# A hybrid decoder block on eight cores: retention head by head in chunks of 114, with the other half of the sequence carried by normed tokens times keys

## What was changed

Retention is computed for 1026 tokens as nine chunks of 114, by single heads, feature-major where the old one was token-major. For the other 1024 tokens no values are projected. Their keys are (`key`: token-major, 32 products of 16 x 256 columns), decayed and rotated (`kp`), and multiplied with the normed but not modulated tokens `xh` (`mt`: 16 x 2 products of 8 x 512 columns); VectorE adds shift1 times the sum of the keys (`ks`). That gives MT, 2048 x 1024 for all heads. A head's starting state is then MT times its value slab (`s0`, 16 products of 256 columns). The state stays in bank 3 and grows there (`kv`), with decay folded into the values (`vdec`) and into the group norm (`dd`, `dd2`); ScalarE copies it out before each chunk. Group norm is two chunks at a time, its root as Ln and Exp on ScalarE, its output written by ScalarE; the norm's gain and the gate are applied behind the transpose (`zt`). Keys of the own tokens are transposed and copied (`kt`); scores are masked (`sc`).

The start is a new list `start_plan`: two x tiles per three w_ada slabs, ten tiles by their end, six more between the key products; three x buffers instead of four. The 25 steps of a head (`ret_side`) are woven between the quarters of the following products: those of an even head between the odd head's values and gates, those of an odd head between the next group's q, k and gates, those of head 7 between `pair_main(0)`. cos and sin are fetched once. The result leaves by head; VectorE's `retbuf` steps and SP wait for it before the second pair of the attention. Slabs of a group of two heads go in the order q, k, g even, two w_ada, v even, v odd, g odd, two w_ada; a v slab is freed by `s0`.

The core of the diff (scheduling, products and waits; buffers, constants and the removed lines of the old stage are left out):

```diff
-        for rg in range(4):
-            ring("w_in", 12 + rg, 0, NKC)
-            ring("w_in", 16 + rg, 0, NKC)
-            for h in (2 * rg, 2 * rg + 1):
-                ring("w_in", 20 + h, 0, NKC)
-                ring("w_in", 28 + h, 0, NKC)
-                for s in later[2 * h:2 * h + 2]:
-                    ring(*s)
+        for j in range(4):
+            loads.append((("w_in", 16 + j, 0, NKC), ring_n % 4, 1))
+            ring_n += 1
+        for r in range(4):
+            ring("w_in", 12 + r, 0, NKC)
+            ring("w_in", 16 + r, 0, NKC)
+            for s in (28 + 2 * r, 20 + 2 * r, 21 + 2 * r, 29 + 2 * r):
+                ring("w_in", s, 0, NKC)
+                if s >= 28:
+                    n = 4 * r + (s % 2) * 2
+                    ring(*later[n])
...
+        start_plan = []
+        for j in range(16):
+            start_plan.append(("mod1", j))
+            if (2 * (j + 1)) // 3 > (2 * j) // 3 and j < 12:
+                start_plan.append(("tp", (2 * (j + 1)) // 3 - 1))
+            if j in (13, 15):
+                start_plan.append(("tp", 8 + (j - 13) // 2))
+        n = 10
+        for j in range(4):
+            for tt in range(8):
+                start_plan.append(("key", j, tt))
+                if tt % 4 == 3 and n < 16:
+                    start_plan.append(("tp", n))
+                    n += 1
+        start_plan += [("ks", u) for u in range(2)] + [("mt", i, u) for i in range(16) for u in range(2)]
...
+        def ret_main(kind, h):
+            items = {"q": [(kind, h, 0, p) for p in range(3)], "k": [(kind, h, 0, p) for p in range(3)],
+                     "g": [(kind, h, a, p) for a in range(2) for p in range(3)],
+                     "v": [(kind, h, 0, c) for c in range(9)]}[kind]
+            return [("rp", it, q) for it in items for q in range(4)]
+
+        def ret_side(h):
+            out = [("kt", h, 0), ("sc", h, 0), ("kt", h, 1), ("kv", h, 0), ("sc", h, 1), ("kv", h, 1), ("kt", h, 2),
+                   ("kv", h, 2), ("sc", h, 2), ("y", h, 0), ("kv", h, 3), ("kv", h, 4), ("y", h, 1), ("kv", h, 5),
+                   ("kv", h, 6), ("zt", h, 0, 0), ("y", h, 2), ("zt", h, 0, 1), ("kv", h, 7), ("y", h, 3),
+                   ("zt", h, 1, 0), ("zt", h, 1, 1), ("y", h, 4), ("zt", h, 2, 0), ("zt", h, 2, 1)]
+            return out
...
+        att_plan = []
+        for r in range(4):
+            a = [e for kind in "qk" for h in (2 * r, 2 * r + 1) for e in ret_main(kind, h)]
+            a += ret_main("g", 2 * r)
+            att_plan += woven(a, ret_side(2 * r - 1)) if r else a
+            att_plan += [("mod", 4 * r), ("mod", 4 * r + 1)]
+            att_plan += ret_main("v", 2 * r) + [("s0", 2 * r)]
+            b = ret_main("v", 2 * r + 1) + ret_main("g", 2 * r + 1)
+            att_plan += woven(b, ret_side(2 * r)) + [("s0", 2 * r + 1)]
+            att_plan += [("mod", 4 * r + 2), ("mod", 4 * r + 3)]
+        att_plan += [("retbuf", 0)] + woven(pair_main(0), ret_side(7)) + [("retbuf", 1)]
...
+            for e in start_plan:
+                if e[0] == "mod1":
+                    j = e[1]
+                    mod_columns(None, None, ("mod", j), ada((1, 0)[j % 2], j // 2))
+                elif e[0] == "tp":
+                    transposes(1, e[1], xh[:, e[1], :] if e[1] < 8 else xn[e[1] % 2], 128)
+                elif e[0] == "key":
+                    _, j, tt = e
+                    sl = place[loads[where["w_in", 16 + j, 0, NKC, 1]][1]]
+                    pe.wait_ge(*E.on("slab", where["w_in", 16 + j, 0, NKC, 1]))
+                    if (j, tt) == (0, 0):
+                        pe.wait_ge(*E.on("hTo", 15))
+                    ps = product(None, *e)
...
+                    _, i_, u = e
+                    ps = product(None, *e)
+                    for tt in range(8):
+                        i = pe.matmul(ps, xh[:, tt, i_ * 128:(i_ + 1) * 128], kp[:, tt, u * 512:(u + 1) * 512],
+                                      start=tt == 0, stop=tt == 7)
+                    i.then_inc(*E.up("pe_key", "full", *e))
...
+            def ret_product(it, q):
+                kind, h, a, p = it
+                s = ("w_in", {"q": 12 + h // 2, "k": 16 + h // 2, "v": 20 + h, "g": 28 + h}[kind], 0, NKC)
+                sl = slab_of(*s)
+                if q == 0:
+                    need_slab(*s)
+                    product(main_no[it] % 3, "rp", *it)
+                    if it == ("q", 0, 0, 0):
...
+                    for kc in range(NKC):
+                        i = pe.matmul(ps[:, 0:256], MT[:, kc, h * 128:(h + 1) * 128], sl[:, kc, :],
+                                      start=kc == 0, stop=kc == NKC - 1)
+                    i.then_inc(*E.up("pe_ret", "full", *e))
+                    E.also("slabfree", where[s])
...
+                elif e[0] == "kv":
+                    c = e[2]
+
+                    pe.wait_ge(*E.on("Sb", h, c))
+                    pe.wait_ge(*E.on("ktok", h, c // 3))
+                    pe.wait_ge(*E.on("vtok", h, c))
+                    pe.matmul(psb[3][:, 0:256], ktok[0:114, c, :], vv2[h % 2][0:114, c, :], start=False, stop=True,
+                              skip_group_check=True).then_inc(*E.up("pe_ret", "full", *e))
...
+                    dv.tensor_tensor(kra, kd, cosb, ALU.mult)._wait_ge(*E.prev()).then_inc(*E.up("dve_key"))
+                    dv.tensor_tensor(krb, kd[:, :, ::-1, :], sinb, ALU.mult)._wait_ge(*E.prev()).then_inc(
+                        *E.up("dve_key", "kdfree", n))
+                    dv.tensor_tensor(kp[:, tt, j * 256:(j + 1) * 256], kra.rearrange("p a b c -> p (a b c)"),
+                                     krb.rearrange("p a b c -> p (a b c)"), ALU.add)._wait_ge(*E.prev()).then_inc(
+                        *E.up("dve_key", "kp", j, tt))
...
+                    dv.scalar_tensor_tensor(MT[:, i, u * 512:(u + 1) * 512], kb[:, u * 512:(u + 1) * 512],
+                                            B1c[:, i:i + 1], mtt[n % 2], ALU.mult, ALU.add)._wait_ge(
+                        *E.prev()).then_inc(*E.up("dve_key", "mttfree", n))
...
+            def rotary(it):
+                kind, h, _, p = it
+                c0, w = parts[p]
+                ps = read("rp", *it)
+                dst = (qT if kind == "q" else kT)[h % 3][:, c0:c0 + w]
+                if it == ("q", 0, 0, 0):
+                    dv.wait_ge(*E.on("rotS"))
+                dv.tensor_tensor(ra, ps[:, 0:w], rotS[:, 0, c0:c0 + w], ALU.mult)._wait_ge(*E.prev()).then_inc(
+                    *E.up("dve_ret"))
+                dv.tensor_tensor(rb[0:64, :], ps[64:128, 0:w], rotS[64:128, 1, c0:c0 + w], ALU.mult
+                                 )._wait_ge(*E.prev()).then_inc(*E.up("dve_ret"))
+                dv.tensor_tensor(rb[64:128, :], ps[0:64, 0:w], rotS[0:64, 1, c0:c0 + w], ALU.mult
+                                 )._wait_ge(*E.prev()).then_inc(*E.up("dve_ret", "free", "rp", *it))
+                dv.tensor_tensor(dst, ra, rb, ALU.add)._wait_ge(*E.prev()).then_inc(
+                    *E.up("dve_ret", "rotated", kind, h, p))
...
+                    for u in range(n):
+                        dv.bn_stats(bnst[0:114, u, :], ps[0:114, u * 256:(u + 1) * 256])._wait_ge(*E.prev()).then_inc(
+                            *E.up("dve_ret"))
+                        dv.bn_aggr(bnmv[0:114, 2 * o + u, :], bnst[0:114, u, :])._wait_ge(*E.prev()).then_inc(
+                            *E.up("dve_ret"))
...
+                    dv.tensor_tensor(r, var, dd2[0:114, h, c], ALU.mult)._wait_ge(*E.prev()).then_inc(
+                        *E.up("dve_ret", "var", h, gi))
+                    dv.wait_ge(*E.on("root", h, gi))
+                    dv.tensor_tensor(r, r, dd[0:114, h, c], ALU.mult).then_inc(*E.up("dve_ret"))
+                    dv.scalar_tensor_tensor(nb, mean, -1.0, r, ALU.mult, ALU.mult)._wait_ge(*E.prev()).then_inc(
+                        *E.up("dve_ret", "nb", h, gi))
...
+                elif e[0] == "retbuf":
+
+                    P = e[1]
+                    dv.wait_ge(*(E.on("full", "s0", 7) if P == 0 else E.on("zsout", 7)))
...
+            def ret_product(it):
+                kind, h, a, p = it
+                ps = psb[psbank.of[("rp",) + it]]
+                if kind == "v":
+                    table("natural_log_exp_and_others")
+                    sc.wait_ge(*E.on("full", "rp", *it))
+                    sc.activation(vv2[h % 2][0:114, p, :], ps[0:114, 0:256], AF.Copy,
+                                  scale=vdec[0:114, p, h:h + 1]).then_inc(*E.up("act_ret", "free", "rp", *it))
+                    E.also("vtok", h, p)
+                else:
                     table("silu_and_others")
...
+                    c0, w = parts[p]
+                    if h >= 2 and (a, p) == (0, 0):
+                        sc.wait_ge(*E.on("free", "zt", h - 2, 2, 1))
+                    sc.wait_ge(*E.on("full", "rp", *it))
+                    sc.activation(sgT[h % 2][:, a, c0:c0 + w], ps[:, 0:w], AF.Silu).then_inc(
```

(42 more changed lines are left out.)

684 lines of the change are left out of this document (288 added, 396 removed).

## The computation

```python
proj = h @ w_in[layer]
qa, ka, va, qr, kr, vr, gr, ga_logit, gb_logit = jnp.split(proj, split_at, axis=-1)
ya = moba_attention(rms_norm(qa), rms_norm(ka), va, rel_bias) @ w_attn_br
qr = rotary(qr); kr = rotary(kr) * 128 ** -0.5            # 8 heads, key 128, value 256
yr = retention(qr, kr, vr)                                # decay 1 - 2**(-5-h) per step
yr = (head_group_norm(yr, ret_norm_g) * silu(gr)) @ w_ret_br
merged = sigmoid(ga_logit) * ya + sigmoid(gb_logit) * yr
x = x + gate1 * (merged @ w_o)
# then norm2, w_up, causal convolution of width 3, silu gate, w_down, residual with gate2
```

## Where the time went without the edit

| | us |
|---|---|
| median of 2 runs | 3176.41 (3173.83 to 3179.0) |
| the profiled execution | 3178.68 |
| its span on the slowest core (core 6) | 3177.1 |
| spans of the 8 cores | 3133.0 to 3177.1 |
| retention, first key product to last transfer | 186 to 1188 |
| attention and the first merge products | 1188 to about 1700 |
| DVE / ACT / PE busy over the span | 1425 / 722 / 2587 |

### Its profile

One profiled execution on the slowest core, in us unless ns is written; L12 is line 12 of the kernel. 1 busy time (PEld: TensorE's weight loads), 2 busy tenths in 40 slices (PEclk: granted clock), 3 DMA queues, 4 the chain that ended last, 5 costly groups with the idle time before them and its releaser, 6 DMA issues.

```text
span 3177.1 us, 54595 instructions; the slowest of 8 cores (3133.0 to 3177.1 us)
## 1 busy us (share of the span) xinstructions
PE 2586.7 (81%) x21144; PEld 1918.8 (60%) x21144; DVE 1425.1 (45%) x3118; ACT 722.2 (23%) x1376; POOL 107.5 (3%) x197
## 2 busy tenths in 40 slices
PE   2256767655665649998987999989799999999999
PEld 2225535524544537677665666679466666668888
DVE  2355444444444452666654212137455555552111
ACT  3301101100110113554642010104333333330000
POOL 1000000000000000000000000000000000000000
PEclk9998888877887869999988999999899999999999
DMA  9952341342332234433463456254444444446553
GB/s 215 202 107 44 55 84 30 54 77 48 56 70 42 55 64 74 92 73 59 78 94 55 74 85 105 47 147 135 108 77 80 80 74 74 74 74 136 127 127 90
DMA packets 74522, 273.42 MB, mean 86 GB/s; under 512 B 11292, under 2 KB 35868, under 8 KB 47772
## 3 DMA queue, kind: packets, MB, share of 16 engines
q0 software_dynamic: 33552, 195.08, 35.8%
q1 hardware_dynamic: 40720, 74.85, 8.0%
HBM read 443.97 MB, written 21.01 MB: 146 GB/s over the span
## 4 chain that ended last, share of the span: by engine, by line
PE 69%; DVE 14%; DMA 12%; issue 2%; ACT 2%; another core or an unknown queue 1%; SPq 0%; DVEq 0%; POOL 0%; ACTq 0%; POOLq 0%
PE ps L530 31%; PE ps L836 10%; PE ps L605 7%; PE ps L697 6%; DMA A<-xw 4%; PE ps L628 4%; PE ps L689 3%; DMA A<-sinT 3%; PE ps L796 2%; DMA zTs<-A 2%; PE ps L751 1%; PE ps L734 1%; DMA slab<-w_ada 1%; DVE A L916 1%; DMA x1s<-A 1%
## 5 line engine op out<-in xcount | busy, mean ns | idle before, releaser
L530 PE MATMUL ps<-hT,slab 128*128 128x342 bf16 (+3 forms) x6464 | 997.4, 316 | 54.5 <-DVE hT L1197 18.6
L530 PEld LDWEIGHTS ps<-hT,slab 128*128 128x128 bf16 x6464 | 620.5, 98 | 428.1 <-issue 72.7
L836 PE MATMUL ps<-slab,A 128*128 128x256 bf16 x2816 | 307.7, 273 | 0.4 <-DVE hT L1197 0.4
L836 PEld LDWEIGHTS ps<-slab,A 128*128 128x128 bf16 x2816 | 275.0, 98 | 33.1 <-issue 0.9
L1195 DVE SCALAR_TENSOR_TENSOR hT<-ps,C,hT 128x342 f32<-128x342 f32 (+1 forms) x264 | 151.3, 573 | 266.4 <-ACT hT L1389 237.3
L697 PE MATMUL ps<-hT,slab 128*128 128x342 bf16 (+1 forms) x1216 | 248.9, 338 | 13.6 <-DVE A L1013 13.5
L1389 ACT ACTIVATE hT<-ps,C 128x342 f32<-128x342 f32 (+1 forms) x264 | 167.8, 636 | 393.4 <-PE ps L530 291.3
L605 PE MATMUL ps<-slab,hT 128*128 128x256 bf16 x2048 | 233.7, 279 | 0.0
L605 PEld LDWEIGHTS ps<-slab,hT 128*128 128x128 bf16 x2048 | 204.3, 100 | 27.6
L1334 ACT ACTIVATE A<-ps,C 128x512 bf16<-128x512 f32 (+1 forms) x216 | 143.4, 669 | 172.8 <-DVE ps L1088 117.0
L1031 DVE SCALAR_TENSOR_TENSOR A<-A,ps 128x342 f32<-128x342 f32 x96 | 49.0, 511 | 278.3 <-PE ps L530 273.7
(11 more groups left out here) (138 smaller groups left out, 2615.1 us busy)
## 6 DMA issues: line engine op xcount, KB each, us to landing
slab<-w_in POOLq DMA_DIRECT2D x52, 1024.0 KB, 10.3
slab<-w_ada POOLq DMA_DIRECT2D x48, 1024.0 KB, 16.0
slab<-w_up POOLq DMA_DIRECT2D x44, 1024.0 KB, 10.0
A<-xw SPq DMA_DIRECT2D x16, 1024.0 KB, 30.7
slab<-w_down POOLq DMA_DIRECT2D x16, 1024.0 KB, 9.0
A<-xw SPq DMA_DIRECT2D x9, 912.0 KB
x1s<-A SPq DMA_DIRECT2D x9, 912.0 KB
slab<-w_ret_br POOLq DMA_DIRECT2D x8, 1024.0 KB, 10.6
```

The costliest lines, as they stand in the source:

```text
L530: i = pe.matmul(ps[:, 0:w], sl[:, kc, m * 128:(m + 1) * 128], rhs(kc), start=kc == 0, stop=kc == nk - 1)
L836: i = pe.matmul(psb[t][:, 0:256], actT[:, kc, t * 128:(t + 1) * 128], sl[:, kk, :], start=kc == 0, stop=kc == NFC - 1)
```

## Timing with the edit

Faster: a run takes 7.9% less time than it did.

The changed kernel takes 0.9209 of the time before, interval [0.9187, 0.9231]: about 2927 us in place of 3178, 251 us less. (The plain median of its runs, 2992.1 us, also holds runs in which one die had a lower clock; the ratios here leave such runs out, for every kernel.) The forecast was 2832 us. The profiled execution took 2929.3 us, with 2927.8 us of span on core 2 and 2865 to 2928 us on the eight cores. So the direction and most of the gain came, and 95 us of it did not.

A forecast was written before the change was run, and what follows sets the result against it. Serial VectorE stretches without products beside them were taken to bound the retention stage. Start 292, dense 411 and stalls 111 make 814 us; first pair 94 and waits 14 make 922 against 1267, giving 2832 us, range 2745 to 2930.

The forecast's parts named there:

- Both just fit: Start stage, key products: VectorE's 1.4 to 1.6 us against TensorE's 1.75, ScalarE's 8.6 against 7.0 + 1.9, so the drains keep up.
- rival (d): Retention stage stays at clock 0.80 though the idling is gone: 152 us more, 2984 us; chance 0.04.
- Retention, dense part: TensorE's products in the retention stage: eight heads 362, seven side lists 34, 16 w_ada slabs 15, in sum 411 us.
- the ring's three waits: Next group's q slab waits for the odd head's v slab: 8.6 us plus 2.4 of lower clock, three times, 33 us.
- Retention, stalls: TensorE's stalls in the retention stage: slab ring 33, even heads' lists 40, VectorE beside q and k 36 + 2, 111 us.
- The y chain and the table loads: Even heads' step lists: ScalarE's group norm chain delays kv, 4 us; alternating Silu and Ln/Exp delays zt, 6 us; 40 for four.
- VectorE beside q and k: Three groups with woven lists: rotations plus steps take VectorE 36.3 us against TensorE's 30.6, gate part adds 5; 12 each, 36.
- The first pair and what follows it: First attention pair 94 us with steps and a slab wait; then 14 us waiting for the zTs transfer and BT (bounds 8 and 18).
- (b): Retention steps hide: banks and list spacing absorb chains and table loads, ring wait and transfer stay; 2754 us, chance 0.19.
- (c): Every y chain and table load is exposed, 25 us instead of 11 in seven lists; 2930 us, chance 0.14.
- (e): Slower than before: the state's chain kv, copy, kv replaces the group norm's, needing 345 us of further stalls; chance 0.02.
- (a): The forecast itself for the whole kernel, 2832 us, own range 2790 to 2885; chance 0.60.

## Review

### Why the prediction was right, and where it was not

**Bound and direction: right.** The old stage was bound by serial work of VectorE with no product beside it; the waits of the earlier trace rows are gone and nothing behind the retention changed. Of the signs that the forecast names, the table loads (71), the four waits for a slab (10.3 to 11.2 us) and the later stages came; the first query product (313 to 336 us on the eight cores, 280 to 305 forecast) and the clock in the stage (0.87 to 0.88 in three of the groups, above 0.9 forecast) did not.

**Start stage: the key stage's fit failed.** The first key product came at 157.7 us (163). From there to the first query product the forecast has 129 us; core 2 took 178.7 and core 6 156.5. The step "Both just fit. At their upper ends the stage is some 10 us longer" was wrong: it compared rates and left out order. The norm of a late tile stands on VectorE right ahead of the transposes and behind the key's own operations, so each of the six tiles holds TensorE up to 4.0 us, 22.4 in all; moving only its place left 8.6 us of waits and 139.6 us of stage. That is worth some 17 us; the time fell by 18. The forecast itself named "the key part leaves TensorE waiting for its drains" as a sign of being wrong. Another 20 us or so are on cores 2 and 3 alone: TensorE at a granted clock of 0.81 while the others had 1.00. The rest, some 10 us on every core, is waits that were left and products at the lower level of the clock behind them. The same 40 us on core 2 and on core 6:

```profile
272.00:312.00 40.00, 39.74 (x151) 16.60 (x153) 19.38 (x29) 12.70 (x19) 0.00 (x0) 0.81 0.07 14
...
272.00:312.00 40.00, 40.00 (x187) 18.09 (x186) 23.54 (x36) 15.80 (x23) 0.00 (x0) 1.00 0.00 1
```

49 products of 512 columns took 13.04 us on core 2, 0.266 us each. That is rival (d)'s level in another stage, and it didn't reach the dense one, here by its window:

```profile
2018.00:2627.00 609.00, 609.00 (x4207) 408.13 (x4205) 351.88 (x649) 213.24 (x388) 23.36 (x44) 1.00 0.43 77
```

The Trainium skill, "TensorE: Matmul & The Clock Gate" (Part 1: The HAM clock gate), puts a current limiter at 13/16 of full speed for a whole die once three of its cores run dense products. The level agrees with the trace's 0.81; the place does not, since cores 0 and 1 of that die had 1.00 at that time.

**Retention, dense part: 411 us predicted, 449.1 measured as busy. This is the step that failed in the retention stage.** All prices were taken at the full clock. Summed over the 280 windows of 2 us from 336 to 896 us, busy time times (1 - granted clock) is 36 us (and 35.5 over the same length in another execution, on core 6): 449 - 36 = 413 us, what was predicted. So counts and prices held, and 36 us went into products at the lower level of the clock, 1.2 GHz, behind waits. The forecast charged that, 2.4 us, to the ring's three waits and nowhere else, 7.2 us. But short waits can have it as well; TensorE at 490 us, behind one of 2.41 us, with its windows:

```profile
490.04 0.27 PE L730 MATMUL ps<-A 114*128 114x256 bf16 x1 [2.41 <-DVE A L996]
490.15 2.96 PE L689 MATMUL ps<-hT,slab 128*128 128x342 bf16 x12
...
490.00:492.00 2.00, 1.96 (x10) 1.21 (x11) 1.36 (x3) 0.38 (x1) 0.00 (x0) 0.71 0.05 8
492.00:494.00 2.00, 2.00 (x9) 1.46 (x8) 1.09 (x3) 0.00 (x0) 0.00 (x0) 0.50 0.00 0
```

The twelve products in which the fall lies took 2.96 us in place of 1.90. Such places are spread over the whole stage, which is why the granted clock there is 0.87 to 0.88 and not 1.00. Not every short wait has one: of `kv`'s fourteen waits (0.7 to 2.6 us) five had the clock at 0.50 right behind them and nine had not, and what decides between them was not worked out. All four 6.6 us waits of `zt` and all three of the slab had it.

**Retention, stalls: 111 us predicted, of which 7.2 were low clock; 109.6 us of waits measured.** The ring: 3 x 8.6 us of wait predicted, 32.7 measured; the median w_in slab took 11.7 us to land where the earlier trace rows have 10.3. The y chain and the table loads were right, in mechanism and size. The lists of the four even heads were to cost 4 us each by the chain and 6 by `zt` 2 waiting for y4: 40 us. Each list has two waits of `kv`, together 4.3 us on average, and one of `zt`, 6.6 us: 43.5 for the four. Behind `kv`'s waits is the copy of the state that stands on ScalarE behind the outputs of y, as the forecast said. The rows at the second of them in the first list:

```profile
421.57 0.56 ACT L1359 ACTIVATE A<-ps,C 114x256 bf16<-114x256 f32 x1
422.02 0.38 ACT L1345 ACTIVATE A<-ps 128x256 bf16<-128x256 f32 x1
422.29 0.48 ACT L1326 ACTIVATE A<-ps,C 114x256 bf16<-114x256 f32 x1
422.76 0.37 PE L730 MATMUL ps<-A 114*128 114x256 bf16 x1 [2.61 <-ACT A L1326]
```

L1359 is the second output of y1, L1345 the copy that `kv` 6 needs. L1326 ends 0.01 us after `kv` starts, so it can't have released it. VectorE beside q and k: 12 us for each of the three odd heads' lists predicted, 36; this step was mis-sized. The three lists have 25.1 us of waits: 10.6 of `kv` in the q and k part, for the same state copies, and 14.5 of the gate products and `zt`, for ScalarE. The gate part's 5 us a list were about right; the 7 us of VectorE in the q and k part measured 3.5, and taking half of the rotation away took only 5 us of waits and gave 2 us of time. VectorE was to be over 85% busy there and was at 76% (26.43 of 35.00 us in 463.70:498.70). The waits of w_ada products for VectorE (6.8 us) and some small ones, 8 us together, the forecast did not have.

**The first pair and what follows it** took 102 us (94) and 19.1 us (14): the zTs transfer needed 20.8 us where 10.8 was taken, and taking its latency out of the way removed the wait.

**The rivals.** (b), 2754 us, needed the waits for table loads and steps to vanish; they don't. (c), 2930 us, lies within 3 us of the measured time for reasons that it did not give: it asked for 25 us of waits a list, and the lists showed (109.6 - 32.7)/7 = 11, the forecast's own number; the excess was the start stage and the clock behind waits. (d) and (e) did not come. The measured 2927 lies outside (a)'s own range, 2790 to 2885, and 3 us inside the upper end of the whole range. That the range held is partly luck, as the start's order and the clock behind short waits were in no rival.

### What to carry to other kernels

A wait of TensorE can cost more than its length, by the products at the lower clock behind it: here 36 us on top of 110, a third more. In the groups it came behind every wait of 6 us and more and behind five of fourteen of 0.7 to 2.6 us, so a stage with many small waits is to be priced with it; the third is this stage's figure. That the rates of two engines "just fit" says nothing of the order within one: look at what stands ahead of each operation that another engine waits for. Functions of two tables that alternate on ScalarE are to be gathered, even if that costs a pass more (here 50 loads fewer, 30 us). And where the profile names a releaser that the waiting instruction doesn't need, look in the program for what it needs, and in the timeline for when that ended.

### What the runs showed of the hardware

The granted clock is 0.51 in a wait of 10.3 us and about 0.59 in the 4 us behind it; with products in the wait it is 1.00 behind it, at about the same DMA share. The Trainium skill, "TensorE: Matmul & The Clock Gate", section "HAM oscillation — how this bites in real kernels", tells of a kernel whose every wait for DMA is followed by cold products; the trace agrees, with 3.48 against 1.91 us for twelve.

Two cores of one die had 0.81 in most of the start stage, from 163 to 326 us, while the two others of the die never had it there. Of the twelve profiled executions of the changed kernel and its variants this one shows it in the start stage on cores 2 and 3, two more on cores 6 and 7, and nine not at all there. It was seen late as well: on cores 0 and 1 in the last 10 to 40 us of this execution, and on cores 4 and 5 from 2658 us on in that of e5_early7. What sets it off stays open.
